# Attention weights as plain f32 transfers with casts on the chip

## The edit

The weights of K, q and V are transferred as f32 on SyncE's queue into tiles of their own, and ScalarE (K, q's parts 1 to 3, V) and VectorE (q's part 0) cast them to bf16. SyncE issues constants, K's weights, input group 0, q's, V's, the halo and input group 1 without a wait between them. GpSimd's queue loads the gates' weights only, once group 0 has landed, and GpSimd scales the halo's input, which VectorE did. The three distance tables are built in one tile, three at a time. The halo's statistics come after all four parts of q. The statistics of groups 2 and 3 and of the memory tokens, and the factors from them, come one block earlier; the order of a gate unit and of scores at the start of a token group changes; the memory's first two key heads are copied together; a few PSUM banks change; and the two stores of the last rows change queues.

```diff
# TensorE
-            warm(48)
+            warm(34)
             raw_k_and_stats(0, 6, 0)
             raw_q(0, 0, 7)
             raw_q(0, 1, 1)
-            halo_stats(0)
             raw_q(0, 2, 2)
             raw_q(0, 3, 3)
+            halo_stats(0)
             v_unit(0, 4)
...
             attend(3)
+            stats_unit(2, 6)
             scores(4)
-            v_unit(1, 6)
+            v_unit(1, 7)
...
                 if bl == 0:
-                    if B == 4:
-                        scores(5)
-                        stats_unit(2, 7)
-                        ga_unit(1, 0)
-                    elif B == 8:
-                        stats_unit(3, side())
-                        scores(9)
-                        ga_unit(2, 0)
-                    else:
-                        mem_stats()
-                        ga_unit(3, 0)
-                        scores(13)
+                    ga_unit(tg, 0)
+                    scores(B + 1)
...
                         attend(B)
+                        if B == 7:
+                            stats_unit(3, side())
+                        else:
+                            mem_stats()
                         scores(B + 1)
# ScalarE
+            def cast(name, out, in_):
+                e.wait_ge(S("w_" + name), 16)
+                act(out, in_, AF.Identity).then_inc(S("cast_" + name), 1)
...
             table(AF.Ln)
+            cast("k", w_k, w_k_f)
             for p in range(len(pieces[0])):
                 piece_squares(0, p)
             e.wait_ge(S("consts"), 16)
             act(esink, consts[:, C_SINK:C_SINK + 4], AF.Exp).then_inc(S("esink"), 1)
             rstd_of(("ss", 0), rstd[0][:, 0:TG], TG, 0)
+            for c in range(1, 4):
+                cast("q%d" % c, w_q[:, c], w_q_f[:, c])
+            cast("v", w_v, w_v_f)
             e.wait_ge(S("xh"), 16)
             act(sqh, xh, AF.Square).then_inc(S("sqh"), 1)
...
             piece_squares(2, 3)
             inverse(3)
+            e.wait_ge(S("q"), 8)
+            rstd_of(("ss", 2), rstd[0][:, 0:TG], TG, 3)
             exps(4)
...
                 if bl == 3 and B < 15:
+                    inverse(B)
+                    if B == 7:
+                        e.wait_ge(S("q"), 8)
+                        e.wait_ge(S("h"), 16)
+                        rstd_of(("ss", 3), rstd[1], TG, 4)
+                    else:
+                        e.wait_ge(S("h"), 24)
+                        mem_rstd()
                     exps(B + 1)
# VectorE
-            build_bias(bias_prev, 128, 257, False)
+            distances()
+            table_columns(0)
             raw(0, 0)
-            build_bias(bias_cur, 128, 258, False)
+            table_columns(1)
             for p in range(1, len(pieces[0])):
                 raw(0, p)
-            build_bias(bias_halo, 0, 256, True)
+            table_columns(2)
+            table_columns(3).then_inc(S("bias"), 1)
+            e.wait_ge(S("w_q0"), 16)
+            e.tensor_copy(out=w_q[:, 0], in_=w_q_f[:, 0]).then_inc(S("cast_q0"), 1)
...
             normed(0, (6, 7))
-            e.wait_ge(S("rstd"), 2)
-            for kc in range(KC):
-                stt(hTh[:, kc, :], xh[:, kc, :], col(C_GX + kc), rstd[0][:, TG:TG + HALO],
-                    ALU.mult, ALU.mult).then_inc(S("hh"), 1)
             q_scaled(0, 3)
...
+            def table_columns(j):
+                dm = dtmp[2]
+                c0, c1 = j * 128, 512 + j * 128
+                ts(bias_tables[:, :, c0:c0 + 128], dm, -8.0 * SLOPES[j], ALU.mult)
+                ts(bias_tables[0:64, :, c1:c1 + 128], dm[64:128], -8.0 * SLOPES[4 + j], ALU.mult)
+                return ts(bias_tables[64:128, :, c1:c1 + 128], dm[0:64], -8.0 * SLOPES[4 + j], ALU.mult)
# GpSimd
-            load("w_k", w_k, wk_d)
...
-            e.wait_ge(S("x0_1"), 16)
-            for c in range(4):
-                load("w_q%d" % c, w_q[:, c], win_d[0][:, c])
-            load("w_v", w_v, wv_d)
+            e.wait_ge(S("x0_4"), 16)
             for c in range(4):
                 load("w_ga%d" % c, w_ga[:, c], win_d[1][:, c])
+
+            e.wait_ge(S("xh"), 16)
+            e.wait_ge(S("consts"), 16)
+            for kc in range(KC):
+                ins = e.tensor_scalar(out=xgh[:, kc, :], in0=xh[:, kc, :], scalar1=consts[:, C_GX + kc:C_GX + kc + 1],
+                                      scalar2=None, op0=ALU.mult)
+            ins.then_inc(S("xgh"), 1)
+            e.wait_ge(S("xgh"), 1)
+            e.wait_ge(S("rstd"), 2)
+            for p in range(2):
+                tt(hTh[:, 4 * p:4 * p + 4, :], xgh[:, 4 * p:4 * p + 4, :],
+                   rstd[0][:, TG:TG + HALO].unsqueeze(1).to_broadcast([128, 4, HALO]), ALU.mult).then_inc(S("hh"), 1)
# SyncE
             e.dma_start(out=consts, in_=consts_d).then_inc(S("consts"), 16)
+            e.dma_start(out=w_k_f, in_=wk_d).then_inc(S("w_k"), 16)
             x_load(0)
-            e.wait_ge(S("x0_4"), 16)
+            for c in range(4):
+                e.dma_start(out=w_q_f[:, c], in_=win_d[0][:, c]).then_inc(S("w_q%d" % c), 16)
+            e.dma_start(out=w_v_f, in_=wv_d).then_inc(S("w_v"), 16)
             e.dma_start(out=xh, in_=xh_d).then_inc(S("xh"), 16)
-            e.wait_ge(S("bias"), 3)
-            e.wait_ge(S("w_ga0"), 16)
             x_load(1)
...
             x_load(3)
+            e.wait_ge(S("sga"), 4)
             e.dma_start(out=memT, in_=memT_d).then_inc(S("memT"), 16)
```

More of the change, by code:

```diff
@@ L233, in build_program @@
     expT = [[[A.alloc([512], BF) for _ in range(2)] for _ in range(2)] for _ in range(2)]
-    bias_prev = A.alloc([2, 512], BF)
-    bias_cur = A.alloc([2, 512], BF)
-    bias_halo = A.alloc([2, 512], BF)
+    bias_tables = A.alloc([3, 1024], BF)
     esB = A.alloc([512], F32)
@@ L251, in build_program @@
     rm = rstd[0][:, 0:256]
-    A.cur = R0 + XS + 20480
-    posf = A.alloc([NPOS], F32)
-    dtmp = [A.alloc([128], F32) for _ in range(4)]
+    w_k_f = A.view(hT_off + 3 * SLAB, [KC, 128], F32)
+    w_v_f = A.view(hT_off + 3 * SLAB + 4096, [KC, 128], F32)
+    w_q_f = A.view(gC_off, [4, KC, 128], F32)
+    xgh = A.view(hT_off + 2 * SLAB + 2048, [KC, HALO], F32)
+    posf = A.view(gA_off, [NPOS], F32)
+    dtmp = [A.view(gA_off + 1088 + s * 1536, [3, 128], F32) for s in range(4)]
     pieces = [[(0, 2), (2, 4), (4, 6), (6, 7), (7, 8)]] + [[(0, 2), (2, 4), (4, 6), (6, 8)]] * 3
@@ L288, in merge_banks @@
     def merge_banks(n):
-        return ((6, 7), (0, 1), (6, 5))[n] if n < 3 else (n % 3, 3 + n % 3)
+        return ((6, 7), (0, 1), (4, 5))[n] if n < 3 else (n % 3, 3 + n % 3)
     def z_banks(t):
@@ L339, in raw_k_and_stats @@
                     if bi == 0 and kc == 0:
-                        e.wait_ge(S("w_k"), 16)
+                        e.wait_ge(S("cast_k"), 1)
                     k = e.matmul(bank(kb), lhsT=w_k[:, kc, :], rhs=xg[:, kc, :], start=kc == 0, stop=kc == KC - 1)
@@ L351, in raw_q @@
                 if bi == 0:
-                    e.wait_ge(S("w_q%d" % c), 16)
+                    e.wait_ge(S("cast_q%d" % c), 1)
                 project(("q", bi, c), b, "q", 4 * bi + c + 1, w_q, c, xg)
@@ L363, in v_unit @@
                 if tg == 0:
-                    e.wait_ge(S("w_v"), 16)
+                    e.wait_ge(S("cast_v"), 1)
                 if tg < 2:
@@ L383, in halo_unit @@
                 for kc in range(KC):
-                    e.wait_ge(S("hh"), kc + 1)
+                    e.wait_ge(S("hh"), kc // 4 + 1)
                     e.matmul(bank(b, 0, 128), lhsT=w_k[:, kc, :], rhs=hTh[:, kc, :], start=kc == 0, stop=kc == KC - 1)
@@ L396, in ga_unit @@
                     e.wait_ge(S("w_ga%d" % c), 16)
-                project(("ga", tg, c), (5, 6, 7, 6)[c], "sga", 4 * tg + c + 1, w_ga, c, hT[tg])
-                turn[0] = 1
+                project(("ga", tg, c), (5, 6, 7, 4)[c], "sga", 4 * tg + c + 1, w_ga, c, hT[tg])
+                turn[0] = 0
             def scores(B):
@@ L403, in scores @@
                     e.wait_ge(S("ident"), 1)
-                    e.wait_ge(S("bias"), 3)
+                    e.wait_ge(S("bias"), 1)
                     e.wait_ge(S("khalo"), 1)
@@ L409, in scores @@
                 for kcb in range(2):
-                    table = bias_cur if kcb == 1 else (bias_halo if B == 0 else bias_prev)
+                    t = 1 if kcb == 1 else (2 if B == 0 else 0)
                     for g in range(2):
@@ L417, in scores @@
                             e.matmul(bank(2 * kcb + g)[o:o + 64, :], lhsT=ident[r:r + 64, r:r + 64],
-                                     rhs=table[r:r + 64, g, :], start=True, stop=False, tile_position=(r, o))
+                                     rhs=bias_tables[r:r + 64, t, g * 512:(g + 1) * 512], start=True, stop=False,
+                                     tile_position=(r, o))
                 for kcb in range(2):
@@ L888, in _ @@
             exps(3)
+            e.wait_ge(S("hh"), 2)
             piece_squares(2, 0)
@@ L899, in _ @@
                 n = tg + 1
```

(57 more changed lines are left out.)

## The computation

```python
h = rmsnorm(x, norm_g)
(q, k, v, g_attn, u_conv, g_conv, q_cross, g_cross, merge) = split(h @ w_in)
# A: causal window of 128, 8 query heads on 2 key heads, ALiBi distances, a sink per head
a = sliding_window_attention(q, k, v, positions, sinks)
y_attn  = (a * silu(g_attn)) @ w_o_attn
# B: GLU, depthwise conv of 31 taps, layer norm, silu
y_conv  = (conformer_conv(u_conv) * silu(g_conv)) @ w_pw + b_pw
# C: 4 heads over 256 normed memory tokens
y_cross = (memory_cross_attention(q_cross, rmsnorm(mem)) * silu(g_cross)) @ w_o_cross
g = sigmoid(merge)
x = x + (g[0] * y_attn + g[1] * y_conv + g[2] * y_cross) @ w_out
return rmsnorm(x, final_norm_g)
```

## Baseline

| | |
|---|---|
| time, median of 3 runs | 686.51 us (685.31 to 686.89) |
| the profiled execution | 686.75 us, span of its slowest core 685.2 us |
| TensorE matmuls (PE) busy | 644.8 us, 94% |
| VectorE (DVE) busy | 322.4 us, 47% |
| ScalarE (ACT) busy | 305.1 us, 45% |
| GpSimd (POOL) busy | 84.6 us, 12% |
| transfers | 58.56 MB |
| chain that ended last | PE 82%, ACT 6%, DVE 4%, issue 3%, DMA 3% |

### Its profile

The page is one execution under the profiler, slowest core; times in us unless marked ns, Lnnn a source line. Parts: engine busy times, 40 slices in busy tenths (PEclk is TensorE's granted clock), DMA queues, the critical chain, the costliest instruction groups (busy, mean ns, idle before and its releaser), DMA issues.

```text
span 685.2 us, 11222 instructions; the slowest of 8 cores (680.8 to 685.2 us)
## 1 busy us (share of the span) xinstructions
PE 644.8 (94%) x3663; PEld 289.6 (42%) x3663; DVE 322.4 (47%) x527; ACT 305.1 (45%) x514; POOL 84.6 (12%) x121
## 2 busy tenths in 40 slices
PE   5887799988999999999998999999999999999994
PEld 4332443444444443443443444444444444444442
DVE  7834565545325453654443433344433444444445
ACT  3148677674236474677767222222222222222224
POOL 4010000040000000002000221121122122122210
PEclk8789999999999999999999999999999999999998
DMA  8978320820844233308990840201013000411113
GB/s 176 184 213 119 94 92 0 134 54 1 164 117 103 58 74 81 81 1 140 169 173 12 118 68 1 93 31 46 17 41 144 32 32 31 155 62 62 56 44 147
DMA packets 25768, 58.56 MB, mean 85 GB/s; under 512 B 3376, under 2 KB 15792, under 8 KB 23792
## 3 DMA queue, kind: packets, MB, share of 16 engines
q0 software_dynamic: 9424, 28.05, 22.8%
q1 hardware_dynamic: 16288, 29.79, 14.9%
HBM read 62.09 MB, written 8.39 MB: 103 GB/s over the span
## 4 chain that ended last, share of the span: by engine, by line
PE 82%; ACT 6%; DVE 4%; issue 3%; DMA 3%; SPq 0%; DVEq 0%; ACTq 0%; POOLq 0%
PE psum L317 49%; PE psum L564 12%; PE psum L586 8%; ACT arena L726 5%; PE psum L503 4%; DVE arena L1008 2%; DMA arena<-xh 2%; DMA arena<-xm 2%; DVE arena L1016 1%; PE psum L370 1%; PE psum L534 1%; PE psum L417 1%; PE psum L423 1%; ACT L726 1%; PE psum L543 1%
## 5 line engine op out<-in xcount | busy, mean ns | idle before, releaser
L317 PE MATMUL psum<-arena 128*128 128x512 bf16 x1664 | 387.2, 382 | 6.3 <-ACT arena L726 3.6
L317 PEld LDWEIGHTS psum<-arena 128*128 128x128 bf16 x1664 | 161.3, 99 | 212.2 <-issue 27.0
L726 ACT ACTIVATE arena<-psum 128x512 bf16<-128x512 f32 (+1 forms) x260 | 146.3, 593 | 207.2 <-PE psum L317 177.6
L1008 DVE TENSOR_TENSOR arena<-psum,arena 128x512 f32<-128x512 f32 (+2 forms) x143 | 106.4, 747 | 150.6 <-PE psum L564 61.1
L726 ACT ACTIVATE arena<-arena 128x512 f32<-128x512 f32 (+6 forms) x152 | 96.0, 642 | 112.2 <-DVE arena L1008 96.3
L1008 DVE TENSOR_TENSOR arena<-arena 128x512 f32<-128x512 f32 (+3 forms) x103 | 64.9, 636 | 87.1 <-ACT arena L726 78.2
L564 PE MATMUL psum<-arena 128*128 128x512 bf16 x384 | 98.5, 379 | 0.0
L1379 POOL TENSOR_TENSOR arena<-arena 128x512 f32<-128x512 f32 (+3 forms) x55 | 56.5, 1031 | 161.4 <-DVE arena L1016 159.2
L1016 DVE SCALAR_TENSOR_TENSOR arena<-psum,arena 128x512 f32<-128x512 f32 (+2 forms) x52 | 37.0, 712 | 52.8 <-PE psum L564 45.1
L726 ACT ACTIVATE arena<-psum,arena 128x512 bf16<-128x512 f32 (+4 forms) x58 | 35.6, 646 | 52.6 <-PE psum L503 33.2
L586 PE MATMUL psum<-arena 128*128 128x512 bf16 x256 | 57.4, 379 | 0.0
(11 more groups left out here) (70 smaller groups left out, 216.6 us busy)
## 6 DMA issues: line engine op xcount, KB each, us to landing
arena<-win POOLq DMA_DIRECT2D x11, 1024.0 KB, 15.6
arena<-xtok SPq DMA_DIRECT2D x16, 512.0 KB, 5.1
arena<-xm SPq DMA_DIRECT2D x15, 512.0 KB, 9.7
arena<-arena SPq DMA_DIRECT2D x96, 67.5 KB, 2.0
out<-arena POOLq DMA_DIRECT2D x12, 512.0 KB, 3.0
arena<-wo POOLq DMA_DIRECT2D x3, 1024.0 KB, 27.5
arena<-arena SPq DMA_DIRECT2D x32, 67.4 KB, 2.1
arena<-win POOLq DMA_DIRECT2D x8, 256.0 KB, 13.2
```

Of the source, the lines that this page charges most:

```text
L317: ins = e.matmul(bank(b), lhsT=w[:, c, kc, :], rhs=src[:, kc, :], start=kc == 0, stop=kc == KC - 1)
L726: return e.activation(out=out, in_=in_, func=func, **kw)
L1008: return e.tensor_tensor(out=out, in0=in0, in1=in1, op=op)
```

## On the chip

The kernel now needs 0.64% less time.

The changed kernel takes 681.47 us (median of 4 runs, 681.15 to 681.87) beside 685.91 us for the kernel before (684.92 to 686.89): a ratio of 0.9936, 95% interval 0.9918 to 0.9953, so 4.4 us faster. All eight cores of the profiled execution end sooner than before; the slowest spans 680.3 us, against 685.2. Times and ratios are of executions in the faster of the chip's two states; one execution of four of the kernel with the halo first, which took 791.14 us in the slower one, is left out.

What follows compares the result with a forecast made beforehand. The prediction took the start's chain of transfers up to the first scores as the bound: 4.8 us there, 1.5 us from later attention blocks and 0.2 us from the last store, 6.5 us together, give 680.0 us, range 675.5 to 684.5.

Steps and rivals of the forecast that it cites:

- Behind the first 80 us TensorE hardly waits, so the gain must come from the start: Whole kernel: TensorE is 94% busy over the span behind the first 80 us, so any gain must come from the start.
- No earlier than before: Start: 5.7 MB take 19 us, plus some of the gates' 7.4; the halo lands near 26 us.
- Scores 4.8 us earlier: Start, block 0: first scores at 32.5 us instead of 37.30, as q's matmuls run early and GpSimd scales the halo.
- q's matmuls ahead of the statistics: Start, TensorE: q's matmuls run ahead of the halo's statistics instead of behind its wait, which was 3.11 us.
- the casts cost ScalarE nothing: Start, ScalarE: five casts of about 1.06 us each fall inside time in which it waits for transfers.
- Shorter waits in the later blocks, 1.5 us: Later attention blocks: shorter waits for the key of the memory and the statistics give 1.5 us.
- The last store, 0.2 us: End of the kernel: putting the last store on another queue gives 0.2 us.
- The way to lose that the forecast named: Start: 3 MB land behind gates' load, four casts precede halo's squares; scores slip 3 us, about 689.5 us; slower 0.10.

## Afterwards

### Why the time came out as forecast, and the reason did not

The forecast was 680.0 us, and the changed kernel took 681.47 us beside 685.91. The direction was right, and the gain of 4.4 us lies near the 6.5 forecast. The account behind it was wrong, and that the number fits is luck: the start, put at a gain of 4.8 us, costs 4.0 us, and the later edits, put at 1.7 us, give 7.4 us. Two errors of 8.8 and 5.7 us nearly cancel.

**The main cause.** The change is faster because of three edits that are not in its name. The new order of work around the attention blocks is worth 4.1 us (685.61 us without it); the bank of the merge's third gate and the queues of the last stores are worth 3.3 us together (684.8 without both). The part in its name, the weights' f32 path with its casts, costs 2.9 us in the order in which it was written: with the weights back on the casting queue, SyncE's order and waits as before and all else kept, the kernel took 678.57 us, 7.4 us faster than the kernel before. With the changed start alone, it took 689.51 beside 685.53. The parts measured singly, 4.0 less 7.4, make a gain of 3.4 us; 4.4 was measured. The 1.0 us between them is within the interval of the change's own ratio, which is 1.2 us to either side.

**"Behind the first 80 us TensorE hardly waits, so the gain must come from the start".** This first step failed. A share of 94% over the span leaves room: in the kernel before, TensorE (slowest core) is busy 582.7 of the 594 us from 80 to 674 us, so it waits 11.3 us there; 3 us of wait lie ahead of block 4's scores, outside the start that the forecast worked out; and behind the last matmul come 8.8 us (mean of the cores) that are not TensorE's at all. The kernel before, at block 4 (scores, V's matmuls and the window of these) and at the third item of the merge:

```profile
75.49 0.64 PE L417 MATMUL psum<-arena 64*64 64x512 bf16 x8 [2.96 <-DVE arena L1008]
...
77.11 3.41 PE L370 MATMUL psum<-arena 128*128 128x128 bf16 x32 [0.44 <-DVE arena L1016]
77.00:80.40 3.40, 3.29 (x32) 3.26 (x32) 1.38 (x2) 1.93 (x4) 0.00 (x0) 0.53 0.35 60
...
377.49 1.89 PE L317 MATMUL psum<-arena 128*128 128x512 bf16 x8 [1.64 <-ACT arena L726]
```

**"No earlier than before": the halo's landing, near 26 us.** The step added up 5.7 MB on the plain queue, the halo among them, at 3.3 us a MB, 19 us, and so left about 7 us for the gates' casting loads. The halo landed at 29.59 us, against 25.40 before. In the first 30 us the gates' loads took 17.1% of the transfer engines' time, 5.1 us, less than the step allowed. The plain queue took 77.0%, 23.1 us, and that is the term that was too small: the transfers up to the halo are 6.0 MB by their sizes, not 5.7; 0.5 MB of the next group, issued behind the halo, had moved by then as well; and the rate in this stretch was 3.5 us a MB.

**"Scores 4.8 us earlier": the first scores at 32.5 us.** They came at 39.39 us, mean of the cores, 3.6 us later than before. The forecast left 6.5 us from the landing to the scores. In the kernel before this stretch takes 11.9 us (25.40 to 37.30 us, slowest core), and in the changed one 10.3 us: squares, statistics, the factor, 4.70 and 2.48 us of GpSimd's scaling, two projections, two copies, in good part one behind another. So the stretch did get shorter, by 1.6 us and not by the 5.4 that the forecast took. Moving the scaling to GpSimd did free VectorE, but GpSimd could not start before the halo was there. With the halo issued ahead of q's and V's weights, and squared and summed ahead of q's work, it landed at 16.6 us, GpSimd had it ready by 27.1 us while V's weights were still on their way, the first scores began 5.0 us sooner than in the changed kernel, and the kernel took 675.83 us, 2.7 us less than with the weights cast on the way. So the path itself is no loss; the place of the halo was.

**q's matmuls ahead of the statistics.** This was right and is seen: 32 matmuls in one piece, 7.07 us, where before the second sixteen alone took 6.06 us behind a wait of 3.11. But what was gained there was waited out again behind it, 4.10 us for the halo's squares; and behind that wait V's 32 matmuls took 2.8 to 3.6 us on seven of the eight cores, where before they took 1.95 on all. That the casts cost ScalarE nothing was right too: it squared the halo 0.1 us after the landing.

**"Shorter waits in the later blocks, 1.5 us".** The right place, and mis-sized by nearly a factor of three: 4.1 us. One piece, putting the statistics of group 2 into the wait ahead of block 4's scores, is worth 2.9 us by itself (684.37 us without it): it fills a wait of 2.9 us, and it keeps the clock up for V's 32 matmuls that follow, 1.95 us on every core instead of 2.7 to 3.5.

**"The last store, 0.2 us".** The right place again, and mis-sized: the time from the last matmul to the end fell by 1.8 us, mean of the cores, when the row that is finished last went from GpSimd's queue to SyncE's and the other half to ScalarE's; with these queues (and the merge's bank) put back it grew by 1.5 us.

**What was not in the sum at all:** the merge's bank, 1.8 us from the start of the merge to the first output rows. The first item's gate is emptied only when ScalarE has finished the branch before and loaded a table of 1.28 us; in the kernel before, the third item waited for it 1.64 us. It stood in the diff as one digit and was passed over.

**The way to lose that the forecast named** (the halo queued behind 3 MB, casts in a row ahead of its squares, first scores 3 us later, 689.5 us) is half of what the start did: the halo did queue, and the scores slipped by 3.6 us; the casts did not hold up the squares. Its 689.5 us was meant for the whole change, which took 681.47; that the start alone took 689.51 is a coincidence to the digit.

### What to carry to other kernels

Moving transfers to one queue changes who lands last: price the last-issued transfer by everything ahead of it and beside it, then add the serial work from its landing to its first use, read from the trace of before and not guessed. Issue first what starts the longest chain, not what is used first: here the halo ahead of the weights, with its work moved along, was worth 5.6 us. A busy share of 94% does not say where the rest lies: a wait of 3 us is a slot, and the 1.9 us of independent matmuls put into it here cost nothing and kept the clock up for those behind it. Judge an edit of many parts by undoing each; the part that names it can be the one that loses.

### What the runs showed of the hardware that was not expected

- A cast on the way costs the transfer engines no less than the plain transfer of the f32 bytes: 7.4 us for each MB of bf16 (2 MB of f32, so 3.7 us a MB) on the casting queue before, 3.3 us for each MB of f32 on the plain one. In the first 30 us the kernel before wrote 2.31 MB by casting and 2.85 MB plain, 7.5 MB of f32 in all; the changed kernel 0.76 and 6.53 MB, 8.05 MB. The new path moves no fewer bytes of f32; it brought q's matmuls 0.9 us forward and the halo's input 4.2 us back.
- One transfer of 512 KB, the halo, takes 11.19 us from issue to landing when it is issued after the input has landed and runs beside casting loads, 21.01 us behind 5.5 MB on its own queue, and 10.5 us behind 2.9 MB.
- The kernel ends 3.2 us after VectorE's last instruction with the last store on SyncE's queue, and 4.7 us after it with the store on GpSimd's (means of the cores).
